# Page loads of a streamed cache, split between the sync engine's queue and ScalarE's

## What was changed

Pages 0 and 2 of a half (partitions 0 to 63) stay with the sync engine. Pages 1 and 3 (partitions 64 to 127) of a half that reuses a slot are issued by ScalarE on its own queue, behind its copies of the sequence whose halves held the slots and ahead of `load_new_keys`, under the same `half_free` condition. The first four halves are still loaded whole by the sync engine, in the projection, and so is the prompt's half. ScalarE waits once for the page table before it starts.

```diff
-    def load_half(self, sp, i):
+    def load_half(self, eng, i, pages=range(4)):
...
-        for pg in range(4):
-            at = sp.value_load(self.pages[0:1, bass.ds(s * NB + 4 * hf + pg, 1)], min_val=0, max_val=src.shape[0] - 1)
+        for pg in pages:
+            at = eng.value_load(self.pages[0:1, bass.ds(s * NB + 4 * hf + pg, 1)], min_val=0, max_val=src.shape[0] - 1)
             half = slice(64 * (pg % 2), 64 * (pg % 2) + 64)
-            sp.dma_start(dst[half, pg // 2, :, :].rearrange("p t c -> p (t c)"),
+            eng.dma_start(dst[half, pg // 2, :, :].rearrange("p t c -> p (t c)"),
                          src[bass.ds(at, 1), :, :].rearrange("g p c -> (g p) c")).then_inc(self.kv_in[i % 4], 16)
...
-                self.load_half(sp, i)
+                self.load_half(sp, i, (0, 2))
...
                     nc.scalar.copy(dst, src).then_inc(out_a, 1)
+                for hf in range(units[s] // 4 or 1):
+                    i = half_of[s, hf]
+                    if i + 4 < len(HALVES) and HALVES[i + 4][0] != NB:
+                        half_free(act, i)
+                        self.load_half(act, i + 4, (1, 3))
                 if s + 2 < NB:
                     act.wait_ge(turned, first[s] + 8)
                     self.load_new_keys(act, s + 2)
...
+            act.wait_ge(self.pages_in, 16)
             out(0)
             act.wait_ge(gclamp, 1)
             nc.scalar.activation(gat[:, :], gat[:, :], ACT.Exp, scale=-1.0).then_inc(gexp, 1)
```

More of the change, by code:

```diff
@@ L547, in load_half @@
             for c in range(2):
-                sp.dma_start(dst[:, c, :, 0:256], self.outs["kv_p"][256 * c:256 * c + 256, 0:256].rearrange("(p t) c -> p t c", t=2)).then_inc(self.kv_in[i % 4], 16)
+                eng.dma_start(dst[:, c, :, 0:256], self.outs["kv_p"][256 * c:256 * c + 256, 0:256].rearrange("(p t) c -> p t c", t=2)).then_inc(self.kv_in[i % 4], 16)
             return
         src = self.ins["cache_kv"].rearrange("(g p t) c -> g p (t c)", p=64, t=2)
-        for pg in range(4):
-            at = sp.value_load(self.pages[0:1, bass.ds(s * NB + 4 * hf + pg, 1)], min_val=0, max_val=src.shape[0] - 1)
+        for pg in pages:
+            at = eng.value_load(self.pages[0:1, bass.ds(s * NB + 4 * hf + pg, 1)], min_val=0, max_val=src.shape[0] - 1)
             half = slice(64 * (pg % 2), 64 * (pg % 2) + 64)
-            sp.dma_start(dst[half, pg // 2, :, :].rearrange("p t c -> p (t c)"),
+            eng.dma_start(dst[half, pg // 2, :, :].rearrange("p t c -> p (t c)"),
                          src[bass.ds(at, 1), :, :].rearrange("g p c -> (g p) c")).then_inc(self.kv_in[i % 4], 16)
```

## What the kernel has to compute

```python
past = kv_pool[page_table].reshape(b, -1, N_KV_SLOTS, NSA_KV_HEADS, HEAD_DIM)   # 8 pages of 128 tokens per sample
kc, vc, kc_end, ks, vs = nsa_context(jnp.concatenate([past, rows4], axis=1), p) # compressed blocks, selected blocks
kw = jnp.concatenate([win_buf, rows_w], axis=1)
o = nsa_core(q, pos, gates, kc, vc, kc_end, ks, vs, kw[:, :, 0], kw[:, :, 1], kw_pos)
```

## The kernel as it stood

| what | before |
|---|---|
| time, median of three runs | 1011.14 us (1008.51 to 1012.0) |
| profiled execution, its time | 1012.05 us |
| its span in the trace | 1010.2 us |
| TensorE busy over the span | 874.9 us (87%) |
| ScalarE busy over the span | 197.9 us (20%) |
| TensorE busy in 140 to 180 us | 34.11 of 40.00 us |
| TensorE busy in 180 to 205 us | 17.93 of 25.00 us |
| TensorE busy in 205 to 256 us | 45.18 of 51.00 us |
| DMA engines' mean share, and rate, 180 to 205 us | 0.90, 210 GB/s |
| page load, issue to landing, shortest, median, longest | 3.5, 5.3, 8.0 us |

### Its profile

How to read it: one execution, slowest core, us unless ns; L and a number is a source line. 1 busy time by engine, 2 the same in 40 slices (tenths; PEclk the granted TensorE clock), 3 DMA queues, 4 the chain that set the end, 5 groups by cost and what they waited for, 6 DMA issues and landing times.

```text
span 1010.2 us, 13665 instructions
## 1 busy us (share of the span) xinstructions
PE 874.9 (87%) x5482; PEld 499.7 (49%) x5482; DVE 315.6 (31%) x687; ACT 197.9 (20%) x474; POOL 123.8 (12%) x143
## 2 busy tenths in 40 slices
PE   7999989797987989989998999889878777787876
PEld 3445545565563556655564555445444444343443
DVE  4162242414536875655451111111111011111110
ACT  1031131202326673660110000000000000000000
POOL 0010014222000011120001111111111011111101
PEclk9999999899998899999888999999999999999999
DMA  9773128758134000008978999999999999999995
GB/s 367 328 235 95 59 65 188 180 133 223 50 125 178 2 1 1 1 1 308 362 291 330 420 412 411 414 419 413 412 415 419 410 417 408 411 416 414 417 410 212
DMA packets 66472, 272.12 MB, mean 269 GB/s; under 512 B 12048, under 2 KB 28367, under 8 KB 40991
## 3 DMA queue, kind: packets, MB, share of 16 engines
q1 hardware_dynamic: 52359, 254.17, 64.7%
q0 software_dynamic: 7376, 12.85, 4.6%
q10 hardware_dynamic: 6672, 4.20, 1.8%
HBM read 264.63 MB, written 19.10 MB: 281 GB/s over the span
## 4 chain that ended last, share of the span: by engine, by line
PE 30%; DMA 18%; SPq 14%; DVE 3%; issue 3%; ACT 2%; POOL 1%; POOLq 0%; DVEq 0%; ACTq 0%
SPq L2219 10%; PE ps L2359 9%; DMA w_b<-in_w_up 8%; SPq L2223 4%; PE ps L2386 4%; PE ps L1498 3%; PE ps L1924 3%; DMA w_b<-in_w_down 3%; DMA w_b<-in_w_gate 3%; DMA room<-in_w_up 3%; PE ps L1406 1%; PE ps L1424 1%; PE ps L1452 1%; ACT w_a L1751 1%; PE ps L2373 1%
## 5 line engine op out<-in xcount | busy, mean ns | idle before, releaser
L2359 PE MATMUL ps<-room 128*64 128x256 f32 x800 | 96.3, 387 | 30.8 <-DMA room<-in_w_up 19.0
L2359 PEld LDWEIGHTS ps<-room 128*64 128x64 f32 x800 | 55.9, 138 | 67.6 <-DMA room<-in_w_up 27.6
L2359 PE MATMUL ps<-w_a,room 128*64 128x256 f32 x576 | 69.2, 390 | 18.1 <-DMA w_a<-in_w_up 9.7
L2273 POOL DMA_INDIRECT out_y<-room,halves x32 | 50.1, 1565 | 280.4 <-ACT room L2539 276.8
L2359 PE MATMUL ps<-w_b,room 128*64 128x256 f32 x576 | 67.6, 383 | 15.4 <-DMA w_b<-in_w_up 9.2
L505 PE MATMUL ps<-w_b,room 128*128 128x454 f32 x192 | 76.6, 552 | 1.0 <-ACT w_a L437 1.0
L2539 ACT ACTIVATE room<-ps,slot_w 128x512 f32<-128x512 f32 x32 | 22.0, 687 | 279.5 <-PE ps L2386 275.2
L989 PE MATMUL ps<-room,w_a 128*128 128x378 f32 x192 | 62.5, 483 | 0.0
L2359 PEld LDWEIGHTS ps<-w_a,room 128*64 128x64 f32 x576 | 40.9, 139 | 43.7 <-DMA w_a<-in_w_up 14.3
L2450 DVE SCALAR_TENSOR_TENSOR room<-room,ps 128x256 f32<-128x256 f32 x32 | 13.5, 421 | 150.5 <-ACT room L2533 150.5
L2359 PEld LDWEIGHTS ps<-w_b,room 128*64 128x64 f32 x576 | 40.0, 137 | 40.1 <-DMA w_b<-in_w_up 14.2
(11 more groups left out here) (380 smaller groups left out, 1237.3 us busy)
## 6 DMA issues: line engine op xcount, KB each, us to landing
room<-in_w_down SPq DMA_DIRECT2D x26, 1024.0 KB, 28.4
room<-in_w_gate SPq DMA_DIRECT2D x25, 1024.0 KB, 27.4
room<-in_w_up SPq DMA_DIRECT2D x25, 1024.0 KB, 28.0
w_a<-in_w_gate SPq DMA_DIRECT2D x18, 1024.0 KB, 27.5
w_a<-in_w_up SPq DMA_DIRECT2D x18, 1024.0 KB, 27.7
w_a<-in_w_down SPq DMA_DIRECT2D x18, 1024.0 KB, 28.2
w_b<-in_w_gate SPq DMA_DIRECT2D x18, 1024.0 KB, 27.7
w_b<-in_w_up SPq DMA_DIRECT2D x18, 1024.0 KB, 28.0
```

What stands on the lines that cost most here:

```text
L2273: pool.indirect_dma_start(out=rows, out_offset=bass.IndirectOffsetOnAxis(ap=self.halves[:, n:n + 1].bitcast(U32), axis=0), in_=yb[:, slot, ...
L2359: ins = nc.tensor.matmul(ps[h * CAP:h * CAP + CAP, bank, 0:FH], xT[:, n // 2 % 2, k, CAP * slot:CAP * slot + CAP], w[k // 4][:, k % 4, h * ...
```

## A guess before measuring

TensorE was taken as nearly always busy in the stream, stopping only for unsorted halves or uncopied PSUM banks. Terms +7.0 -1 -3 gave about +3 us, a little more if ScalarE fetches page numbers slower: 1014.5 us, range 1006 to 1022.

## Timing with the edit

New time over old: 1.0063, so slower.

| | before | changed |
|---|---|---|
| time, median | 1010.31 us (four runs, 1008.51 to 1012.0) | 1018.1 us (four runs, 1017.0 to 1019.52) |
| profiled execution, its time | 1012.05 us | 1019.52 us |
| its span | 1010.2 us | 1017.7 us |
| TensorE busy over the span | 874.9 us | 882.3 us |

The ratio of changed to before is 1.0063, 95% interval 1.0036 to 1.009: slower.

A forecast was written before the change was run, and what follows sets the result against it.

The forecast's parts named there:

- The start: Beginning of the stream: pure cost of +7.0 us, since pages there were already in time and ScalarE's issues delay TensorE.
- the two places named: Beginning of the stream: two issues delay the gates' Exp, 2.35 us; four delay the copy releasing the long products, 4.7 us.
- The middle: Middle of the stream: earlier pages save 4 us of waiting, ScalarE's delay eats about 3 us a sequence; 1 us gained.
- the end: Last page loads of the stream: second halves come about 2.3 us earlier, TensorE waits less for sorted pages; 3 us gained.
- One to one to the end: Streaming stretch, about 145 to 250 us: what follows depends on it, so a gain or loss should reach the end unchanged.
- The other side: Two queues land both partition halves side by side, starving waits go, ScalarE finds slack: about 1005 us; faster given chance 0.22.

## Review

### Why the prediction was right in its direction, and where its sizes were off

**The main cause.** The kernel became slower because ScalarE works in program order and six page issues of the start stand ahead of two of its instructions on TensorE's path: two ahead of the gates' Exp, four ahead of the copy that releases the first long products (the multiplication by the compression weights). The first stretch of the stream, from the first turn to the end of those products, grew from 39.28 to 50.62 us. With both instructions put first and every upper page still on ScalarE's queue, it took 39.38 us and the kernel 1011.85 us beside 1011.84 us of before (ratio 1.0002, 0.9966 to 1.0038). With the time alone, one-word loads on ScalarE and all pages on the sync engine, it took 51.60 us and the kernel was 1.4% slower.

**The forecast.** About 1014.5 us, 3.4 us more, was forecast; 1018.1 us was measured, 7.8 us more. That lies inside the range of 1006 to 1022 us, but more than twice the forecast change, and it is not because the sum was right: the start cost 4.3 us more than forecast, the rest of the stream 4.9 us more, and 3.5 us, for which the sum has no term, came back in the prompt's attention; that part is luck.

**The start, forecast at +7.0 us.** The mechanism was right: the two places named were the two that cost. Each issue takes 1.04 us on ScalarE (4.16 us for four), near the 1.17 us read from the sync engine. TensorE's waits grew by 2.17 us behind the gates (2.15 to 4.32) and by 4.11 us at the long products, 6.3 us together. The size was off, +11.34 us, because the sum priced only waits. After each of them TensorE ran at a lower granted clock, on its 1.2 GHz level, 0.50 of full speed from 155.57 to 161.24 us, and the long products took 22.28 us and not 20.59; with the copy put first they took 20.59 us again. The same matmuls of the stretch kept it busy for 5.77 us more; 4.34 us of that lie behind ScalarE's first page issue, and 1.43 us ahead of it, in a piece whose clock was low in four of the seven traces and full in three, with the change in both groups.

**The middle, forecast at -1 us, and the end, at -3 us.** This step failed. The argument was that a second issuing engine brings the second half of a pair about 2.3 us earlier, of which ScalarE's delays would take a part in the middle and nothing at the end. The pages did come earlier: GpSimd began on the second half of the last sample 3.7 us earlier in the middle (14.80 us after the stretch's first turn and not 18.46) and 3.0 us earlier at the end (17.03, not 20.06); with all pages on the sync engine and ScalarE losing the time to one-word loads it began no earlier than before (18.55 and 20.83). What the sum had wrong is the price. In the middle the waits for pages fell by 5.55 us to none, but ScalarE's four issues ahead of its next copy raised the waits for that engine by 4.86 us (1.52 to 6.38), where about 3 us was counted, and the matmuls behind them ran slower by 2.05 us: 25.00 us became 26.35. At the end 4.50 us of waits for pages went, but the wait for ScalarE, put at nothing there, grew by 3.44 us (1.32 to 4.76) and the matmuls by 0.57 us: 24.42 us became 23.93, a gain of 0.5 us and not 3.

Whether the earlier pages are worth anything once ScalarE holds nothing up is open. Issuing twelve of them one by one between ScalarE's copies brought its waits back to 2.8 us, but sent the pages out later; TensorE then waited 12.1 us for them (10.0 before) and the kernel was not faster (ratio 1.0024, 0.9997 to 1.0052). Page loads issued early by an engine with nothing on TensorE's path were not tried. The room is limited, as far as the traces show: the DMA engines' share was 1.06 from 192 to 204 us of the kernel before at 245 GB/s, and 1.03 and 0.99 in two such stretches of the changed kernel at 252 and 242 GB/s.

The Trainium skill, "DMA: Bandwidth & Descriptors", section "Issuing engines are not separate DMA queues", says that transfers started by different engines run on the same 16 DMA engines, and that a second issuer only saves the time of issuing. The trace agrees: full engines at nearly the same rate with one issuer or two, and issue time saved, the last eight pages of the stream in 5.0 us (241.01 to 246.01) and not 9.33 us.

**One to one to the end.** Forecast was that a loss in the stream reaches the end unchanged. In the profiled executions 12.2 us lost in the stream became 7.5 us of span (1010.2 to 1017.7), mostly because the prompt's attention took 64.19 us and not 67.64 us, at a granted clock of 0.94 and not 0.90. That piece does not follow the stream: cut at the same instructions it took 67.65 us with the one-word loads, whose stream was the longest of all, 62.72 us with both instructions put first, and 64.56 to 64.64 us in the other three kernels tried. So the 3.5 us are a difference between executions and say nothing against the step; what sets the clock there stays open.

**The other side, about 1005 us.** The strongest rival in the prediction needed landing itself to shorten with two queues. Landing did not shorten: over the page loads of the stream the median was 5.6 us before, 5.3 us (sync engine) and 6.0 us (ScalarE) after (the 5.3 us of the table of before counts the 16 loads of the projection too).

### What to carry to other kernels

An engine that computes in program order is not a free second issuer: price what stands directly behind each issue, here 1.04 us apiece with the page number read first, and put the instructions that others wait for ahead of the issues. Data that lands earlier is a gain only if the engine that waited for it is then free to run: here the second halves came 3.0 and 3.7 us earlier, and TensorE waited instead for the engine that had issued them. And price a new wait of TensorE with the slower matmuls behind it: at the start 6.3 us of new waits came with 4.3 us of them.

### What the runs showed of the hardware that was not expected

The DMA engines were full at well below the rate that they reach elsewhere. From 192 to 204 us of the kernel before, a share of 1.06 moved 245 GB/s, and from 198 to 204 us, with hardly anything but page loads into 64 partitions, 1.04 moved 240 GB/s; the experts' weights move 414 GB/s at nearly the same share:

```profile
900.00:950.00 50.00, 39.36 (x277) 20.18 (x273) 5.89 (x13) 3.21 (x6) 5.75 (x4) 1.00 1.02 414
```

The Trainium skill, "SBUF — State Buffer", section "Can I just issue two DMAs to hit both halves?", says that two transfers to partitions 0 and 64 serialize, and that only one transfer over all 128 partitions reaches all ports. The two rates fit that, but no run here loads pages over 128 partitions, so it is not shown.

Half-speed matmuls mostly followed a long wait of TensorE, but not by a simple rule. In the changed kernel eight turns took 1.97 us after a wait of 4.32 us, and 1.09 us before the change after one of 2.15 us. With the page issues spread between ScalarE's copies, eight turns took 1.07 us after a wait of 4.08 us and 1.94 us after one of 1.47 us. The clock also differs between executions with like waits: the first 33 matmuls of the stream, ahead of anything that the change moves, took 8.20 us at a granted clock of 1.00 before, 8.92 us at 0.81 in the changed kernel and 9.58 us at 0.66 with the page issues spread.
